# Norm gains applied to the turned input, by chunk of 128 columns, in place of the weights

### What is the reference?

```python
def first_block(x, ...):
    for layer in range(DEPTH):
        f = swiglu(rms_norm(h, ffn_pre_g[layer, 0]), w_gate, w_up, w_down)    # ffn00, ffn10
        h = h + 0.5 * rms_norm(f, ffn_post_g[layer, 0])
        n = rms_norm(h, mix_pre_g[layer])                                     # mix0, mix1
        m = gmlp_mixer(n, ...) if layer < N_A_LAYERS else mla_mixer(n, k_nope, k_rope, v, ...)
        h = h + rms_norm(m, mix_post_g[layer])
        f = swiglu(rms_norm(h, ffn_pre_g[layer, 1]), ...)                     # ffn01, ffn11
        h = h + 0.5 * rms_norm(f, ffn_post_g[layer, 1])
        if layer == N_A_LAYERS - 1:
            k_nope, k_rope, v = shared_kv(h, kv_norm_g, ...)                  # kv
    return h
...
def second_block(x, ...):
        h = rmsnorm(x, g_mix[l])                                              # mix2
        z = h @ w_in[l]
...
        x = x + merged @ w_out[l]
        h2 = rmsnorm(x, g_ffn[l])                                             # ffn2
        ff = (jax.nn.silu(h2 @ w_gate[l]) * (h2 @ w_up[l])) @ w_down[l]
        x = x + ff
```

### Which lines change?

The gain is multiplied onto the turned input in the flips instead of onto the weights in the splits. A flip of a bank becomes four operations of 128 columns on ScalarE and four on VectorE, each with its own chunk's scale. Two stages that share one turned input ("kv" and "ffn10") keep the gain on the weights; for all others the splits are one operation of 1024 columns. At the start the flips now stand behind the gains' arrival.

```diff
+        BOTH = ("kv", "ffn10")
...
             def high(s, n, gain=None, width=None, each=None):
...
-                if gain is not None:
+                if gain in BOTH:
                     for c in range(2):
...
-            def flip_high(t, bank, at=0):
+            def flip_high(t, bank, at=0, gain=None):
 
                 act.wait_ge(sem("flip_full"), count("flip_full"))
-                nc.scalar.copy(kthi[:, at:at + 4, t * P:(t + 1) * P], ps[:, bank, :].rearrange("p (c n) -> p c n", c=4)
-                               ).then_inc(sem("flip_high"), 1)
+                if gain is None:
+                    ins = nc.scalar.copy(kthi[:, at:at + 4, t * P:(t + 1) * P], ps[:, bank, :].rearrange("p (c n) -> p c n", c=4))
+                else:
+                    for c in range(at, at + 4):
+                        ins = nc.scalar.activation(kthi[:, c, t * P:(t + 1) * P], ps[:, bank, (c - at) * P:(c - at + 1) * P],
+                                                   ACT.Copy, scale=gcol[:, gain_col[gain] + c:gain_col[gain] + c + 1])
+                ins.then_inc(sem("flip_high"), 1)
...
-            flip_high(0, 6)
-            flip_high(0, 7, 4)
             act.wait_ge(sem("gcol_ready"), 1)
+            flip_high(0, 6, 0, "ffn00")
+            flip_high(0, 7, 4, "ffn00")
             highs([0, 1, 2, 3], "ffn00")
...
-            act.wait_ge(sem("f_gained"), 1)
+            act.wait_ge(raw_in[4], 32 * use[4] + 32)
...
             def low(s, n, gain=None, width=None, each=None):
...
-                if gain is not None:
+                if gain in BOTH:
...
-            def flip_low(t, bank, at=0):
+            def flip_low(t, bank, at=0, gain=None):
 
                 dve.wait_ge(sem("flip_high"), count("flip_high"))
                 cut = slice(t * P, (t + 1) * P)
-                nc.vector.tensor_tensor(ktlo[:, at:at + 4, cut], ps[:, bank, :].rearrange("p (c n) -> p c n", c=4),
-                                        f32(kthi[:, at:at + 4, cut]), ALU.subtract).then_inc(sem("kt_ready"), 1)
+                if gain is None:
+                    ins = nc.vector.tensor_tensor(ktlo[:, at:at + 4, cut], ps[:, bank, :].rearrange("p (c n) -> p c n", c=4),
+                                                  f32(kthi[:, at:at + 4, cut]), ALU.subtract)
+                else:
+                    for c in range(at, at + 4):
+                        k = gain_col[gain] + c
+                        ins = nc.vector.scalar_tensor_tensor(out=ktlo[:, c, cut], in0=ps[:, bank, (c - at) * P:(c - at + 1) * P],
+                                                             scalar=gcol[:, k:k + 1], in1=f32(kthi[:, c, cut]),
+                                                             op0=ALU.mult, op1=ALU.subtract)
+                ins.then_inc(sem("kt_ready"), 1)
...
-            nc.vector.tensor_tensor(f_raw, f_raw, gcol[:, k:k + KC].unsqueeze(2).to_broadcast([P, KC, 8]), ALU.mult
-                                    ).then_inc(sem("f_gained"), 1)
```

More of the change, by code:

```diff
@@ L721, in h_squares, with after_ffn @@
                 squares(h[:, t, :], f"{name}{t}", t, None)
-            def flip_high(t, bank, at=0):
+            def flip_high(t, bank, at=0, gain=None):
                 act.wait_ge(sem("flip_full"), count("flip_full"))
-                nc.scalar.copy(kthi[:, at:at + 4, t * P:(t + 1) * P], ps[:, bank, :].rearrange("p (c n) -> p c n", c=4)
-                               ).then_inc(sem("flip_high"), 1)
-            def after_ffn(post, pre, rest):
+                if gain is None:
[5 more added lines that the diff above has]
+                ins.then_inc(sem("flip_high"), 1)
+            def after_ffn(post, pre, rest, gain=None):
                 acc_squares(post, 0, 0)
@@ L736, in after_ffn @@
                 acc_squares(post, 1, 0)
-                flip_high(0, 6)
-                flip_high(0, 7, 4)
+                flip_high(0, 6, 0, gain)
+                flip_high(0, 7, 4, gain)
                 act.wait_ge(sem("down_done"), count("down_done"))
@@ L741, in after_ffn, with after_rows @@
                 h_squares(pre, 0)
-                flip_high(1, 6)
-                flip_high(1, 7, 4)
+                flip_high(1, 6, 0, gain)
+                flip_high(1, 7, 4, gain)
                 h_squares(pre, 1)
-            def after_rows(post, pre, done, then):
+            def after_rows(post, pre, done, then, gain):
                 then(0)
@@ L822, in _ @@
             squares(h[:, 1, :], "pre_ffn001", 1, None)
-            flip_high(1, 6)
-            flip_high(1, 7, 4)
+            flip_high(1, 6, 0, "ffn00")
+            flip_high(1, 7, 4, "ffn00")
             ffn_first("ffn00", "pre_ffn00")
@@ L834, in _ @@
             rest = ffn_rest("ffn00", "pre_ffn00", following("mix0"))
-            after_ffn("post_ffn00", "pre_mix0", rest)
+            after_ffn("post_ffn00", "pre_mix0", rest, "mix0")
             def spatial_weights():
@@ L854, in _ @@
             done = latest(W_OUT[-1])
-            after_rows("post_mix0", "pre_ffn01", done, following("ffn01"))
+            after_rows("post_mix0", "pre_ffn01", done, following("ffn01"), "ffn01")
             ffn_first("ffn01", "pre_ffn01")
@@ L907, in _ @@
             rest = ffn_rest("ffn10", "pre_kv", following("mix1"))
-            after_ffn("post_ffn10", "pre_mix1", rest)
+            after_ffn("post_ffn10", "pre_mix1", rest, "mix1")
             def uq_high(i):
@@ L1000, in _ @@
             done = latest(WO[-1])
-            after_rows("post_mix1", "pre_ffn11", done, following("ffn11"))
+            after_rows("post_mix1", "pre_ffn11", done, following("ffn11"), "ffn11")
             ffn_first("ffn11", "pre_ffn11")
@@ L1004, in _ @@
             rest = ffn_rest("ffn11", "pre_ffn11", following("mix2"))
-            after_ffn("post_ffn11", "pre_mix2", rest)
-            act.wait_ge(sem("f_gained"), 1)
+            after_ffn("post_ffn11", "pre_mix2", rest, "mix2")
+            act.wait_ge(raw_in[4], 32 * use[4] + 32)
             act.wait_ge(*latest(4))
@@ L1163, in _ @@
             highs(OUT2[6:8])
-            after_rows(None, "pre_ffn2", None, following("ffn2"))
+            after_rows(None, "pre_ffn2", None, following("ffn2"), "ffn2")
             ffn_first("ffn2", "pre_ffn2")
@@ L1329, in flip_low_pair, with after_ffn @@
                                         ).then_inc(sem("kt_ready"), 1)
-            def after_ffn(post, k, rest):
+            def after_ffn(post, k, rest, gain=None):
                 count("tile0_done")
@@ L1338, in after_ffn @@
                 rest[1]()
-                flip_low(0, 6)
-                flip_low(0, 7, 4)
+                flip_low(0, 6, 0, gain)
+                flip_low(0, 7, 4, gain)
                 acc_gained(post, k, 1, 0)
@@ L1343, in after_ffn, with after_rows @@
                 renew(post, 1)
-                flip_low(1, 6)
-                flip_low(1, 7, 4)
-            def after_rows(post, k, done, then):
+                flip_low(1, 6, 0, gain)
+                flip_low(1, 7, 4, gain)
+            def after_rows(post, k, done, then, gain):
                 def renewed(t):
@@ L1439, in _ @@
                 nc.vector.tensor_scalar(dst, dst, -PI_DOWN, None, ALU.max).then_inc(sem("ang_ready"), 1)
-            flip_low(0, 6)
-            flip_low(0, 7, 4)
+            flip_low(0, 6, 0, "ffn00")
+            flip_low(0, 7, 4, "ffn00")
             lows([0, 1, 2, 3], "ffn00")
-            flip_low(1, 6)
-            flip_low(1, 7, 4)
+            flip_low(1, 6, 0, "ffn00")
+            flip_low(1, 7, 4, "ffn00")
             ffn_first("ffn00", "pre_ffn00")
@@ L1451, in _ @@
             rest = ffn_rest("ffn00", "pre_ffn00", following("mix0"))
-            after_ffn("post_ffn00", 0, rest)
+            after_ffn("post_ffn00", 0, rest, "mix0")
             count("tile0_done")
@@ L1508, in _ @@
             done = latest(W_OUT[-1])
-            after_rows("post_mix0", 1, done, following("ffn01"))
+            after_rows("post_mix0", 1, done, following("ffn01"), "ffn01")
             ffn_first("ffn01", "pre_ffn01")
@@ L1562, in _ @@
             rest = ffn_rest("ffn10", "pre_kv", following("mix1"))
-            after_ffn("post_ffn10", 3, rest)
+            after_ffn("post_ffn10", 3, rest, "mix1")
             def uq_low(i):
@@ L1652, in _ @@
             done = latest(WO[-1])
-            after_rows("post_mix1", 4, done, following("ffn11"))
+            after_rows("post_mix1", 4, done, following("ffn11"), "ffn11")
             ffn_first("ffn11", "pre_ffn11")
@@ L1656, in _ @@
             rest = ffn_rest("ffn11", "pre_ffn11", following("mix2"))
-            after_ffn("post_ffn11", 5, rest)
+            after_ffn("post_ffn11", 5, rest, "mix2")
             dve.wait_ge(raw_in[4], 32 * use[4] + 32)
@@ L1862, in _ @@
             done = latest(OUT2[7])
-            after_rows(None, None, done, following("ffn2"))
+            after_rows(None, None, done, following("ffn2"), "ffn2")
             ffn_first("ffn2", "pre_ffn2")
```

### What did one profiled run look like?

One profiled execution on the slowest core, in us unless ns is written; L12 is line 12 of the kernel. 1 busy time (PEld: TensorE's weight loads), 2 busy tenths in 40 slices (PEclk: granted clock), 3 DMA queues, 4 the chain that ended last, 5 costly groups with the idle time before them and its releaser, 6 DMA issues.

```text
span 1380.0 us, 19348 instructions
## 1 busy us (share of the span) xinstructions
PE 1363.8 (99%) x6428; PEld 1132.9 (82%) x6428; DVE 854.1 (62%) x1349; ACT 776.5 (56%) x1251; POOL 45.8 (3%) x76
## 2 busy tenths in 40 slices
PE   7999999999999999999999999999999999999999
PEld 5888888888888888888888888888888888888887
DVE  6655565766755556755556677555566756665553
ACT  6555557544755555655556576555566675655552
POOL 0000000000000001000001010000002000000000
PEclk9999999999999999999999999999999999999999
DMA  7766635665666663666563347666555654575660
GB/s 254 242 209 214 217 117 183 202 209 176 197 203 192 200 190 122 220 196 205 186 206 100 95 150 232 206 189 188 157 145 175 207 166 140 161 236 183 184 205 36
DMA packets 198047, 251.62 MB, mean 182 GB/s; under 512 B 17806, under 2 KB 136940, under 8 KB 197996
## 3 DMA queue, kind: packets, MB, share of 16 engines
q1 hardware_dynamic: 197872, 250.94, 57.8%
q10 hardware_dynamic: 124, 0.03, 0.0%
HBM read 249.86 MB, written 1.05 MB: 182 GB/s over the span
## 4 chain that ended last, share of the span: by engine, by line
PE 96%; DVE 2%; ACT 1%; issue 1%; POOL 0%; DMA 0%; SPq 0%; DVEq 0%; ACTq 0%
PE ps L1889 30%; PE ps L1891 30%; PE ps L1890 30%; PE ps L1915 2%; PE ps L2021 2%; PE ps L2178 0%; ACT whi L603 0%; PE ps L2530 0%; DVE wlo L1199 0%; PE ps L2358 0%; PE ps L2359 0%; DVE wlo L1202 0%; PE ps L2205 0%; DMA h<-in_x 0%; POOL stat L579 0%
## 5 line engine op out<-in xcount | busy, mean ns | idle before, releaser
L1199 DVE SCALAR_TENSOR_TENSOR wlo<-raw,gcol,whi 128x512 fp32r<-128x512 f32 (+1 forms) x600 | 419.7, 746 | 276.4 <-ACT whi L603 276.3
L1889 PE MATMUL ps<-whi,kthi 128*128 128x512 f32 (+2 forms) x1384 | 549.6, 397 | 4.8 <-DVE wlo L1199 4.5
L1891 PE MATMUL ps<-whi,ktlo 128*128 128x512 f32 (+2 forms) x1384 | 538.0, 389 | 0.0
L1890 PE MATMUL ps<-wlo,kthi 128*128 128x512 f32 (+2 forms) x1384 | 537.3, 388 | 0.0
L603 ACT ACTIVATE whi<-raw,gcol 128x512 fp32r<-128x512 f32 (+1 forms) x600 | 398.0, 715 | 232.7 <-PE ps L1891 230.5
L1889 PEld LDWEIGHTS ps<-whi,kthi 128*128 128x128 f32 x1384 | 260.7, 188 | 57.2 <-issue 5.4
L1891 PEld LDWEIGHTS ps<-whi,ktlo 128*128 128x128 f32 x1384 | 260.4, 188 | 54.5
L1890 PEld LDWEIGHTS ps<-wlo,kthi 128*128 128x128 f32 x1384 | 261.1, 189 | 49.4
L1207 DVE TENSOR_TENSOR wlo<-raw,whi 128x1024 fp32r<-128x1024 f32 x140 | 169.9, 1224 | 109.8 <-ACT whi L607 109.5
L607 ACT CAST whi<-raw 128x1024 fp32r<-128x1024 f32 x140 | 145.5, 1050 | 130.6 <-PE ps L1891 130.6
L1889 PE MATMUL ps<-whi,hthi 128*128 128x512 f32 x400 | 156.0, 390 | 0.0
(11 more groups left out here) (228 smaller groups left out, 782.4 us busy)
## 6 DMA issues: line engine op xcount, KB each, us to landing
raw<-in_ffn_w_gate SPq DMA_DIRECT2D x176, 256.0 KB, 2.9
raw<-in_ffn_w_up SPq DMA_DIRECT2D x176, 256.0 KB, 3.1
raw<-in_ffn_w_down SPq DMA_DIRECT2D x160, 256.0 KB, 3.3
raw<-in_w_in SPq DMA_DIRECT2D x80, 256.0 KB, 3.4
raw<-in_gmlp_w_in SPq DMA_DIRECT2D x64, 256.0 KB, 3.1
raw<-in_w_gate SPq DMA_DIRECT2D x44, 256.0 KB, 2.9
raw<-in_w_up SPq DMA_DIRECT2D x44, 256.0 KB, 3.1
raw<-in_w_down SPq DMA_DIRECT2D x40, 256.0 KB, 3.3
```

The lines of the kernel that those rows point to most:

```text
L1199: ins = nc.vector.scalar_tensor_tensor(out=wlo[:, s, cut], in0=raw[:, s, cut], scalar=gcol[:, k:k + 1], in1=f32(whi[:, s, cut]), op0=ALU.m ...
L1889: nc.tensor.matmul(dst, lhs[0], rhs[0], start=first, stop=False)
L1890: nc.tensor.matmul(dst, lhs[0], rhs[1], start=False, stop=False)
L1891: return nc.tensor.matmul(dst, lhs[1], rhs[0], start=False, stop=last)
```

### How fast was the old version?

| | |
|---|---|
| profiled execution | 1381.71 us, span 1380.0 us |
| TensorE matmul busy | 1363.8 us, 99% |
| VectorE, ScalarE busy | 854.1 us (62%), 776.5 us (56%) |
| granted TensorE clock | 9 in every one of the 40 slices |
| chain that ended last | PE 96%, DVE 2%, ACT 1%, issue 1% |
| slots split with gain, 300 | ScalarE two of 715 ns, VectorE two of 746 ns each |
| slots split without gain, 140 | ScalarE one of 1050 ns, VectorE one of 1224 ns each |
| flips of 512 columns, 40 | ScalarE 586 ns, VectorE 686 ns |

### What did the forecast say?

TensorE, busy 99% of the span, was taken as the bound. Feed-forward ends 3.9 us, row products 3.3, start 0.6 and 0.7, less 0.5 in the last mixer, gave about 8 us: 1389 us, range 1384 to 1394.

### Did it help?

Run time went up by 0.71%.

The changed kernel takes 1390.98 us (median, 1390.33 to 1391.46) against 1381.4 us for the kernel before in the same comparison: the ratio is 1.0071, 95% interval 1.0059 to 1.0083. The profiled executions took 1390.33 and 1381.71 us.

The account below looks back on a forecast made before the run.

Parts of the forecast that it names:

- Cheaper splits buy almost nothing: Weight splits on ScalarE and VectorE: TensorE waits only 4.5 us in total for those with gain, 3.4 us at the start.
- A bank of turned input comes about 1.1 us later: Turns behind feed-forward stages: TensorE waits 0.7 us for the second row tile, 0.6 us for the first; 3.9 us over three.
- the slack: Second row tile's turn: its product starts about 0.35 us after the first of two subtractions must have ended.
- The two engines' surpluses add: Per bank, four operations cost about 1.0 and 1.3 us, replacing 0.55 and 0.65, so it comes about 1.1 us later.
- Behind row products the first turn has room: Behind three row products: VectorE's longer queue costs about 0.4 us there, 0.7 us at the following turn; 3.3 us for three.
- The start costs 1.3 us: At the start, first splits queue behind slower flips: 0.6 us, and 0.7 us for the second tile.
- The last mixer gives back 0.5 us: In the last mixer, faster splits give back about 0.5 us.
- The strongest way to the other side: At turns, overlap and cheaper splits use up only the slack, and the start gains: 1381 us; chance within 0.2% 0.10.

### Why was the prediction right?

The main cause: the flips of the turned input (ScalarE's copies to kthi and VectorE's subtractions to ktlo) became longer at places where TensorE has almost nothing else to do until they end. With the longer flips alone, and weights split as before, the kernel took 1393.28 us against 1380.83 us. With the cheaper weight splits alone it took 1379.81 us. In the changed kernel TensorE waits 6.8 us for the flips' last part, ktlo; before, no such wait is listed.

- *Cheaper splits buy almost nothing, since TensorE is busy 99% of the span.* Right. On their own they took 71 us from ScalarE's busy time and 46 us from VectorE's, and changed the time by a ratio of 0.9992 (0.9982 to 1.0001). More of their use shows together with the longer flips: behind the first two row products they shorten the queues in which the flips stand, by 0.4 to 0.5 us each.
- *A bank of turned input comes about 1.1 us later, and after the slack TensorE waits some 0.6 to 0.7 us at each turn behind a feed-forward stage.* The mechanism is right, the size somewhat too small. From the turn to the product that needs it, it took 0.83 us more for the second row tile and 0.95 us for the first. So such an end costs 1.9 us, where 1.3 was predicted. That a bank comes 1.1 us later was nearly right (1.0 measured), but by luck, since the prices of the parts were off and cancelled: four operations of 128 columns took 1.14 us on ScalarE (1.0 estimated) and 1.12 us on VectorE (1.3 estimated). Both estimates added up whole durations, though the operations overlap; the one for ScalarE also came from a copy without a scale, and four such copies take 0.79 us. The slack was taken too large: a bank's subtraction and the product stood about 0.3 us apart, but after the change, when TensorE waits, the product still begins 0.15 us after the subtraction has ended. That leaves about 0.16 us of slack.
- *The two engines' surpluses add, because VectorE's subtraction waits for ScalarE's last chunk of the bank.* The runs agree. In the changed kernel ScalarE's fourth operation ends at 209.00 us and VectorE's first begins at 209.03. At one and the same turn the delay was 0.23 us with four plain copies and subtractions, 0.40 us with only ScalarE in four scaled operations, and 0.83 us with both.
- *Behind row products the first turn has room, but VectorE's longer queue delays the renewal of h, and with it the second turn, 0.4 us, and then its product, 0.7 us: 1.1 us each.* Right in the sum, 1.22, 1.24 and 1.17 us, and only in part by the steps. The first turn's room did not suffice: its product came 0.37 us behind the matmul ahead of it instead of 0.23 (349.08 to 349.45 us), which with the slower matmul behind it costs about 0.2 us at each of the three. The renewal cost less than forecast: at the first row product TensorE began the second turn at 353.67 us, while VectorE's two renewals ran from 352.77 to 354.18, and the turn took 1.23 us instead of 1.03. At the second it is the same, and at the third the renewal delays nothing. The second turn's product cost 0.7 to 0.9 us.
- *The start costs 1.3 us.* Wrong in this profile: 0.18 us. The first product came 0.30 us later and the second tile's 0.83 us, but against that stands a stretch that the change doesn't explain: the first matmuls started 0.43 us apart, until 17.35 us before and until 15.50 us after, so that 13 were slow before and 8 after, at about 0.2 us each. This gave back 0.99 us. With the longer flips alone, where the pace changed about as late as before, at 17.62 us, the start cost 1.34 us.
- *The last mixer gives back 0.5 us.* It gave back about 0.75 us: of 0.78 us that TensorE sat idle there behind a late split, 0.03 us were left.

The sum was 8 us; the profiles differ by 8.6 us and the medians by 9.6 us. That the sum came so near is in part luck: the ends behind feed-forward stages cost 5.6 us instead of 3.9, and the start 0.2 us instead of 1.3. The strongest way to the other side, that the short operations overlap enough to stay within the slack, fails already with plain copies, which cost 3.6 us.

The form with the scale is the greater part of the loss. Four operations of 128 columns without a scale, on each engine, took the kernel to 1384.47 us; the same four with a scale per partition to 1393.28 us. On ScalarE an operation with the scale took 383 ns, a plain copy 297 ns. The Trainium skill, ScalarE: Activation LUTs, section "What ACT_TABLE_LOAD costs", says that each [128,1] pointer operand adds about 93 ns to an activation; by the 86 ns here the trace agrees.

### What carries over to other kernels?

Look for where a result goes from engine to engine with nothing else to do for the engine that bounds the kernel: there, beyond a slack of 0.2 us, each further part of a microsecond counted whole, while 117 us less busy time on two engines beside it counted about 1 us. A multiplication that was moved from many hidden operations onto few exposed ones was a loss here, though it was far less work. Price the exposed chain by the exact form, with its scale and its width and by the distance at which such operations follow each other, from a row of the same kernel, and take the slack from the bounding engine's next use of the result, less the time that the signal takes.

### What did the runs show of the hardware?

The first matmuls behind the empty start come 0.43 us apart, the later ones 0.23 us, and where this changes moved by itself: at 17.35 us in the kernel before, 15.50 us in the changed one, and 17.62 us with the flips alone. The profile's views read a granted clock of 1.00 over the whole stretch, but they count time without a record as 1.00. In the traces themselves the first record of the clock, 1.00 (the level of 2.4 GHz), begins at 17.40, 15.57 and 17.67 us, just where the pace changes. Ahead of it TensorE had turned the first tile, had sat idle for 3.4 to 4.2 us and had run slow products. What clock was granted there is not on record; that it was the lower level, 1.2 GHz, is an inference from the pace, which is about half the later one. The start of the products does not set the moment: with four plain operations they began at 11.81 us, 0.15 us later than before the change, and the record began at 14.92 us. At about 0.2 us per matmul this alone moves a run by about a microsecond, as much as the whole effect of the cheaper splits.

A scale per partition cost VectorE about 60 ns in an operation of 128 columns from PSUM (343 ns with multiplication and subtraction, 281 ns with the subtraction alone). The prediction's row for VectorE, 344 ns, had the multiplication in it; its row for ScalarE, 266 ns, had no scale. Four operations in a row, which overlap, took 1.12 us on VectorE with the scale and 0.88 us without, and 1.14 and 0.79 us on ScalarE.
